# Hybrid decoder block: merge, recurrence, projections and output dealt out over 16 attention steps, w_out streamed, P*V with queries on partitions

## What was changed

The order of the phases is new. A chunk is now 16 attention steps, one for each half unit: scores of step k, then the transposes (even k) or P*V (odd k) of the unit before, then one share of everything else: projections of the chunk, a pair of recurrent tiles in three parts (`rx`, `gates`, `rec`), merges of chunk n-1, and in the last steps its output projection and the next chunk's input. The last unit's transposes and P*V run in the next chunk's first two steps. w_out is no longer resident: it is four more pieces of the stream. The exponential writes bf16 probabilities that are not divided; P*V now puts queries on partitions (16 matmuls of 64 columns for 4 of 512), the result is divided there (`yo`), gated (`yg`) and transposed back (new phase YT, 4 transposes and one ScalarE eviction). The attention gate is projected with tokens on partitions, from two pieces at a time. Buffers that shared memory are apart, some rings are shorter, `yga` is double. The parts of the diff that matter ("..." marks what is left out):

```diff
-NP = 34
+NP = 38
...
+        def rx(i):
+            yield "RX", n, 2 * i
+            yield "RX", n, 2 * i + 1
+            yield "CV", n, 2 * i
+            yield "CV", n, 2 * i + 1
+
+        def gates(i):
+            yield "CB", n, 2 * i
+            yield "GA", n, 2 * i
+            yield "CB", n, 2 * i + 1
+            yield "GA", n, 2 * i + 1
+
+        def rec(i):
+            yield "RG", n, 2 * i
+            yield "RS", n, i
+            yield "RG", n, 2 * i + 1
+            yield "RY", n, 2 * i
+            yield "RY", n, 2 * i + 1
...
+        proj = {
+            0: [("Q", n, 2), ("Q", n, 3)],
+            1: [("V", n, 0), ("V", n, 1), *rx(0)],
+            2: [("AG", n, 0), ("AG", n, 1), ("AG", n, 2), ("AG", n, 3), *gates(0)],
+            3: [*merge(0), *rec(0)],
+            4: [*merge(1), *rx(1)],
+            5: [("Q", n, 4), ("Q", n, 5), *merge(2)],
+            6: [*gates(1), ("Q", n, 6), ("Q", n, 7), *rec(1)],
+            7: [*merge(3), *rx(2)],
+            8: [*merge(4), *gates(2)],
+            9: [*merge(5), *rec(2)],
+            10: [("AG", n, 4), ("AG", n, 5), ("AG", n, 6), ("AG", n, 7)],
+            11: [*rx(3), *merge(6)],
+            12: [*gates(3), *merge(7), *ahead("Fs", 0, 1)],
+            13: [*rec(3), *out(0, 1)],
+            14: [*out(2), *ahead("Ft", 0, 1), *ahead("Fs", 2, 3), *out(3, 4)],
+            15: [*out(5, 6), *ahead("Ft", 2, 3), *out(7)],
...
+        for k in range(16):
+            u = k // 2
+            prev = (n, u - 1) if u else (n - 1, 7)
+            yield "S", n, k
+            if prev[0] >= 0:
+                if k % 2 == 0:
+                    yield "T", prev[0], 2 * prev[1]
+                    yield "T", prev[0], 2 * prev[1] + 1
+                else:
+                    yield "PV", prev[0], prev[1]
+                    if u == 0:
+                        yield "VP", n - 1, 0
+            yield from proj[k]
+            if prev[0] >= 0 and k % 2:
+                yield "YT", prev[0], prev[1]
+            if k == 7:
                 yield "KP", n, 0
         yield "KP", n, 1
...
-    yga = sb("yga", [128, 8, TC], BF16)
+    yga = [sb("yga%d" % i, [128, 8, TC], BF16) for i in range(2)]
-    PE_ = sb("probs", [128, 4, 4, 256], BF16)
-    PTM = sb("PTM", [128, 2, 4, 512], BF16)
-    AW = sb("AW", [128, 8, TC], F32)
+    probs = [sb("probs%d" % i, [128, 4, 258], BF16) for i in range(3)]
+    e2 = sb("e2", [128, 2, TC], F32)
+    yo = sb("yo", [128, 512], F32)
+    yg = [sb("yg%d" % i, [128, 512], BF16) for i in range(2)]
+    PTb = [sb("PT%d" % i, [128, 4, 512], BF16) for i in range(2)]
+    At = [sb("At%d" % i, [128, TC], F32) for i in range(2)]
+    sg = [sb("sg%d" % i, [128, TC], F32) for i in range(4)]
...
-                elif ph == "S" and i == 4 and ch + 1 < nch:
+                elif ph == "S" and i == 9 and ch + 1 < nch:
...
             def AG(ch, i):
-                project(("AG", ch, i), weights("AG", ch, i), i % 2, hT[ch % 2])
+                t0 = i % 4 * 128
+                wait_room(e, ("AG", ch, i))
+                for k in range(2):
+                    ws = weights("AG", ch, i, k)
+                    for d in range(8):
+                        ins = e.matmul(bank(("AG", ch, i))[:, k * 256:(k + 1) * 256], lhsT=hT[ch % 2][:, d, t0:t0 + 128],
+                                       rhs=ws[:, d, :], start=(d == 0), stop=(d == 7))
...
             def Tr(ch, k):
                 H = ch * 16 + k
-                e.wait_ge(S["nrm"], 4 * (H + 1))
...
                 for r in range(2):
                     c0 = (2 * p + r) * 64
-                    for kb in range(2):
-                        ins = e.matmul(bank(("PV", ch, u))[r * 64:(r + 1) * 64, :], lhsT=vbuf[:, b + kb, c0:c0 + 64],
-                                       rhs=PT(u)[:, r * 2 + kb, :], start=(kb == 0), stop=(kb == 1))
+                    for j in range(4):
+                        o0 = (4 * r + j) * 64
+                        for kb in range(2):
+                            ins = e.matmul(bank(("PV", ch, u))[:, o0:o0 + 64], lhsT=PT(u)[:, r * 2 + kb, j * 128:(j + 1) * 128],
+                                           rhs=vbuf[:, b + kb, c0:c0 + 64], start=(kb == 0), stop=(kb == 1))
+                ins.then_inc(S["tiles"], 1)
+
+            def YT(ch, u):
+                U = ch * 8 + u
+                e.wait_ge(S["yg"], U + 1)
+                wait_room(e, ("YT", ch, u))
+                bb = bank(("YT", ch, u))[:].bitcast(BF16)
+                for c in range(4):
+                    ins = e.transpose(bb[:, c * 128:(c + 1) * 128], yg[U % 2][:, c * 128:(c + 1) * 128], ident[:])
                 ins.then_inc(S["tiles"], 1)
...
                 wait_room(e, ("O", ch, k))
-                for m in range(8):
-                    ins = e.matmul(bank(("O", ch, k))[:], lhsT=mrg[:, m, tt * 128:(tt + 1) * 128], rhs=wo[:, m, hf * 512:(hf + 1) * 512],
-                                   start=(m == 0), stop=(m == 7))
+                for j in range(2):
+                    ws = weights("O", ch, k, j)
+                    for m in range(8):
+                        ins = e.matmul(bank(("O", ch, k))[:, j * 256:(j + 1) * 256], lhsT=mrg[:, m, tt * 128:(tt + 1) * 128],
+                                       rhs=ws[:, m, :], start=(m == 0), stop=(m == 7))
                 ins.then_inc(S["tiles"], 1)
...
-                        e.activation(out=SC[s][:, k, :], in_=SC[s][:, k, :], func=AF.Exp, scale=-1.0, bias=nm[s][:, k:k + 1],
-                                     accum_out=den[s][:, k:k + 1]).then_inc(S["ex"], 1)
+                        e.activation(out=P(H)[:, k, 0:257], in_=SC[s][:, k, :], func=AF.Exp, scale=-1.0, bias=nm[s][:, k:k + 1],
+                                     accum_out=den[U % 2][:, c:c + 1]).then_inc(S["ex"], 1)
...
+                elif ph == "YT":
...
+                    e.activation(out=yga[ch % 2][:, 4 * p:4 * p + 4, b * 128:(b + 1) * 128],
+                                 in_=bank(("YT", ch, i))[:].bitcast(BF16)[:, 0:512].rearrange("p (j q) -> p j q", j=4),
+                                 func=AF.Identity).then_inc(freed(("YT", ch, i)), 1)
...
-                elif ph == "N":
-                    H = ch * 16 + i
...
-                        e.tensor_scalar(out=P(H)[:, k, :], in0=SC[s][:, k, 0:256], scalar1=rden[s][:, k:k + 1], scalar2=None,
-                                        op0=ALU.mult).then_inc(S["nrm"], 1)
...
                 elif ph == "PV":
-                    p, b = i // 4, i % 4
+                    p, b, U = i // 4, i % 4, ch * 8 + i
+                    e.wait_ge(S["ex"], 8 * (U + 1))
+                    if U >= 2:
+                        wait_read(e, ("PV", (U - 2) // 8, (U - 2) % 8))
+                    e.reciprocal(out=rden[U % 2][:], in_=den[U % 2][:]).then_inc(S["rc"], 1)
+                    e.wait_ge(S["rc"], U + 1)
                     wait_tile(e, ("PV", ch, i))
-                    for j in range(4):
-                        wait_read(e, ("AG", ch, 4 * p + j))
-                    if ch and i == 0:
-                        wait_tile(e, ("mo", ch - 1, 15))
-                    e.scalar_tensor_tensor(out=yga[:, 4 * p:4 * p + 4, b * 128:(b + 1) * 128],
-                                           in0=bank(("PV", ch, i))[:].rearrange("p (j q) -> p j q", j=4), scalar=0.5,
-                                           in1=AW[:, 4 * p:4 * p + 4, b * 128:(b + 1) * 128], op0=ALU.mult,
-                                           op1=ALU.mult).then_inc(freed(("PV", ch, i)), 1)
+                    if U:
+                        e.wait_ge(S["yg"], U)
+                    e.tensor_tensor(out=yo[:].rearrange("p (a b) -> p a b", a=8), in0=bank(("PV", ch, i))[:].rearrange("p (a b) -> p a b", a=8),
+                                    in1=rden[U % 2][:].rearrange("p (a b) -> p a b", b=1).broadcast_to([128, 8, 64]),
+                                    op=ALU.mult).then_inc(freed(("PV", ch, i)), 1)
+                    wait_read(e, ("PV", ch, i))
+                    wait_read(e, ("AG", ch, i))
+                    if U >= 2:
+                        wait_tile(e, ("YT", (U - 2) // 8, (U - 2) % 8))
+                    e.scalar_tensor_tensor(out=yg[U % 2][:], in0=yo[:], scalar=0.5, in1=sg[i % 4][:], op0=ALU.mult,
+                                           op1=ALU.mult).then_inc(S["yg"], 1)
                     n = ch * 8 + i
```

More of the change, by code:

```diff
@@ L35 @@
 DC_HBA, DC_HBX, DC_HBG, DC_S, DC_HS, DC_NSINK = 0, 8, 16, 32, 40, 48
-P_RX, P_RG, P_K, P_V, P_Q, P_AG, P_ML, P_MO = 0, 4, 8, 9, 10, 14, 18, 26
+P_K, P_Q, P_V, P_RX, P_AG, P_RG, P_ML, P_MO, P_O = 0, 1, 5, 6, 10, 14, 18, 26, 34
 SEMS = """setup_v setup_a identf ident tiles bank0 bank1 bank2 bank3 bank4 bank5
- ld_pv ld_gpre ld_gpost ld_dmask ld_wga ld_wgx ld_wo
- ws0 ws1 ws2 ws3 ws4 ws5 xt0 xt1 xres0 xres1 xres2 st0 st1 st2
+ ld_pv ld_gpre ld_gpost ld_dmask ld_wga ld_wgx
+ ws0 ws1 ws2 ws3 ws4 ws5 xt0 xt1 xres0 xres1 st0 st1
  ssf rs1 rstf h
  xrh cst cv0 cva cvb_ cv cvb a e2 w hm u y hst tg ygr
```

(163 more changed lines are left out.)

122 lines of the change are left out of this document (37 added, 85 removed).

## What the kernel has to compute

```
h = rms_norm(x, pre_norm_g)
rnn_x | rnn_gate | q | k | v | attn_gate | merge_logits = h @ w_in     # widths 1024 1024 1024 256 256 1024 2048
c = causal_depthwise_conv(rnn_x, conv_w, conv_b)                       # 4 taps
y_rnn = rg_lru(c, ...)           # block-diagonal gates r, i; a = exp(-8 r softplus(-lam)); h_t = a h_(t-1) + sqrt(1 - a^2) (i c)
br_rnn = (y_rnn * silu(rnn_gate)) @ w_rnn_out
scores = q @ k^T / 8 + alibi, masked to the last 128 keys              # 16 query heads, 4 key heads, head width 64
m = max(rowmax(scores), sink); p = exp(scores - m)
probs = p / (sum(p) + exp(sink - m))
y_attn = probs @ v
br_attn = (y_attn * silu(attn_gate)) @ w_attn_out
merged = g_rnn * br_rnn + g_attn * br_attn                             # g = sigmoid(merge_logits + b)
x = x + rms_norm(merged @ w_out, post_norm_g)
```

## Baseline

| | before |
|---|---|
| median of 3 runs (lowest to highest) | 2055.68 us (2054.8 to 2056.29) |
| profiled execution | 2053.13 us |
| its span on the slowest core (cores: 2044.7 to 2051.6) | 2051.6 us |
| mean granted TensorE clock of the cores | 0.880 to 0.883 |
| busy: TensorE, weight loads, VectorE, ScalarE, GpSimd | 1427.8, 640.6, 1070.9, 947.9, 414.3 us |
| first matmul that uses a streamed weight starts at | 175.98 us |
| first and last of the 16 K evictions of ScalarE start at | 266.5 and 1852.4 us |
| division of the probabilities on VectorE, 512 instructions, 349 ns each | 146.3 us |

### One profiled run, no edit

How to read it: one execution, slowest core, us unless ns; L and a number is a source line. 1 busy time by engine, 2 the same in 40 slices (tenths; PEclk the granted TensorE clock), 3 DMA queues, 4 the chain that set the end, 5 groups by cost and what they waited for, 6 DMA issues and landing times.

```text
span 2051.6 us, 30327 instructions; the slowest of 8 cores (2044.7 to 2051.6 us)
## 1 busy us (share of the span) xinstructions
PE 1427.8 (70%) x7168; PEld 640.6 (31%) x7168; DVE 1070.9 (52%) x2766; ACT 947.9 (46%) x2084; POOL 414.3 (20%) x591
## 2 busy tenths in 40 slices
PE   0002566897759865997659864997669874997688
PEld 0001132343224422443224432443224432443233
DVE  1001566466655576456655575456654665466733
ACT  1001555455544654465444654465545654455422
POOL 2000310142013400251013400251014300241011
PEclk9998787799779986899779986999879986999889
DMA  9999121145114521244114521244114421343133
GB/s 139 124 116 165 56 93 63 52 135 174 52 46 141 173 91 54 94 154 144 52 50 136 175 92 54 90 151 151 52 62 146 163 93 41 113 151 117 52 104 113
DMA packets 54956, 216.72 MB, mean 106 GB/s; under 512 B 6368, under 2 KB 6368, under 8 KB 54112
## 3 DMA queue, kind: packets, MB, share of 16 engines
q1 hardware_dynamic: 53568, 194.33, 28.9%
q0 software_dynamic: 1216, 20.45, 8.4%
HBM read 218.42 MB, written 34.60 MB: 123 GB/s over the span
## 4 chain that ended last, share of the span: by engine, by line
PE 40%; issue 18%; DVE 15%; ACT 12%; another core or an unknown queue 5%; DMA 5%; POOL 4%; DVEq 1%; ACTq 1%; POOLq 0%; SPq 0%
PE bk L374 27%; PE bk L481 7%; DMA xt<-x 5%; DVE probs L761 4%; DVE cacc L692 4%; ACT SC L624 3%; PE bk L440 3%; POOL cacc L850 2%; ACT PTM L644 1%; ACT AW L579 1%; DVE SC L745 1%; DVE AW L719 1%; PE sbk L428 1%; ACT AW L573 1%
## 5 line engine op out<-in xcount | busy, mean ns | idle before, releaser
L374 PE MATMUL bk<-hT,wring 128*128 128x512 bf16 x3200 | 791.6, 405 | 113.0 <-DMA wring<-scr 113.0
L374 PEld LDWEIGHTS bk<-hT,wring 128*128 128x128 bf16 x3200 | 323.5, 103 | 534.1 <-issue 217.4
L624 ACT ACTIVATE SC<-SC,nm 128x257 f32<-128x257 f32 x512 | 254.3, 498 | 361.0 <-DVE nm L745 360.6
L440 PE MATMUL bk<-ident,probs 128*128 128x128 bf16 x1024 | 107.0, 268 | 316.6 <-DVE probs L761 316.6
L692 DVE SCALAR_TENSOR_TENSOR cacc<-xr,pv,cacc 128x512 f32<-128x512 f32 x192 | 144.3, 751 | 216.0 <-POOL cacc L850 201.7
L745 DVE CUSTOM_DVE_ANT_0 SC<-sbk,dmask_sb,dc 128x256 f32<-128x256 f32 x512 | 216.9, 480 | 61.6 <-PE sbk L428 61.5
L440 PEld LDWEIGHTS bk<-ident,probs 128*128 128x128 bf16 x1024 | 81.2, 120 | 343.3 <-issue 343.3
L555 ACT ACTIVATE xr<-bk 128x512 f32<-128x512 f32 x64 | 38.2, 598 | 273.4 <-PE bk L374 273.4
L761 DVE TENSOR_SCALAR probs<-SC,rden 128x256 bf16<-128x256 f32 x512 | 146.3, 349 | 26.2 <-DVE rden L754 23.1
L481 PE MATMUL bk<-wo,mrg 128*128 128x512 bf16 x512 | 151.1, 454 | 2.5 <-POOL mrg L879 2.5
L879 POOL TENSOR_TENSOR mrg<-PTM 128x512 bf16<-128x512 f32 x64 | 81.1, 1268 | 273.2 <-DVE PTM L792 273.2
(11 more groups left out here) (79 smaller groups left out, 1762.1 us busy)
## 6 DMA issues: line engine op xcount, KB each, us to landing
wring<-scr SPq DMA_DIRECT2D x272, 512.0 KB, 4.7
xt<-x SPq DMA_DIRECT2D x32, 512.0 KB, 6.1
xres<-x SPq DMA_DIRECT2D x32, 512.0 KB, 7.0
out<-xres SPq DMA_DIRECT2D x32, 512.0 KB, 2.9
scr<-wP POOLq DMA_DIRECT2D x3, 2048.0 KB, 112.9
scr<-wP POOLq DMA_DIRECT2D x8, 512.0 KB, 29.6
scr<-wP POOLq DMA_DIRECT2D x1, 4096.0 KB, 171.4
scr<-wP POOLq DMA_DIRECT2D x3, 1024.0 KB, 65.0
```

The source lines that it names most:

```text
L374: ins = e.matmul(bank(key)[:], lhsT=ws[:, d, j * 128:(j + 1) * 128], rhs=rhs[:, d, :], start=(d == 0), stop=(d == 7))
L440: ins = e.transpose(bb[:, c0:c0 + 128], P(H)[:, i, kb * 128:(kb + 1) * 128], ident[:])
L624: e.activation(out=SC[s][:, k, :], in_=SC[s][:, k, :], func=AF.Exp, scale=-1.0, bias=nm[s][:, k:k + 1], accum_out=den[s][:, k:k + 1]).then ...
```

## Timing with the edit

The edit cost 5.4% of the run time.

The changed kernel is slower: 2169.07 us median (2163.29 to 2209.38, 4 runs) against 2055.35 us, a ratio of 1.0542 with a 95% interval of 1.0512 to 1.0571. The profiled execution took 2166.96 us, its span is 2165.3 us on the slowest core.

The account below looks back on a forecast made before the run. The prediction took TensorE to bound the kernel, by its waits and clock rather than its work. Its terms, 176 + 150 + 7 x 188 + 85, gave 1727 us; it predicted 1735 us, range 1650 to 1870.

Parts of the forecast that it names:

- The transposes' wait for the divided probabilities: Attention stretch: transposes wait 316.6 us for divided probabilities; exponentials placed a step ahead, with projections between, were to remove this.
- neither bounds: Steady chunk: VectorE falls from 134 to some 118 us, ScalarE rises to 123; neither sets the chunk's time.
- A chunk's matmuls come to 169 us at full clock: TensorE, each chunk: 129 us projections and output, about 32 us other work, plus added P*V, YT and half-width costs.
- P*V's short matmuls: P*V, each chunk: 128 short matmuls cost 9.8 us instead of 8 x 0.63, at 0.61 us for eight transposes.
- At the dense stretch's 93% the chunk takes 182 us; I allow 188 for in-order waits.: Steady chunk: about 169 us of work at the old dense stretch's 93% gives 182 us; 188 allows for in-order waits.
- 19 us for waits and clock: Steady chunk: the allowance between about 169 us of matmul work at full clock and the 188 us forecast.
- The clock would be nearly full: TensorE in steady chunks: work priced at full clock, 218 ns a matmul, where the old attention stretch had clock 0.76.
- The start stays, at 176 us, and chunk 0 takes 150 us.: Kernel start: first weight arrives at 176 us, behind the casts; chunk 0, without merges, takes 150 us instead of some 210.
- The tail: Kernel end: the last merge and output take 85 us.
- The four terms of the prediction: Whole kernel: start 176, chunk 0 150, seven chunks of 188, last merge and output 85; in all 1727 us.
- The way to slower: Each of 16 steps exposes its chain at clock 0.76: 240 us a chunk, about 2150 us; chance of slower 0.06.

## Review

### Why the change made the kernel slower, and why the prediction was wrong

The kernel became slower (2169.07 us against 2055.35) mainly because the new order puts the recurrent gates' matmuls into TensorE's fixed list before ScalarE has cast their input. TensorE stands there for 235.5 us (47.8 before the change). With only the list altered, so that the casts come one step ahead of the gate matmuls, the kernel took 2006.65 us, 162 us less; with the gate matmuls fed from other data and not waiting for the casts at all it took 2001.01 us (one run). The second cause is one residual buffer fewer: with three again (and one buffer for the scaled output) it took 2112.03 us, 57 us less. With both edits it took 1947.64 us, so all the rest of the change together, with its other waits, is a gain of 108 us. Both causes and this gain are shown by runs.

The prediction, step by step:

- *The transposes' wait for the divided probabilities, 316.6 us, goes.* Right: no such row is left.
- *VectorE falls from 134 to 118 us a chunk, ScalarE rises to 123; neither bounds.* The loads are right (120.3 and 120.6 us in the window of one chunk). "Neither bounds" was wrong in effect: both take their work in one fixed order, and TensorE waits for where they are in it, not for their load. That ScalarE was idle for half of the chunk did not help a cast that stood behind four exponentials and an eviction.
- *A chunk's matmuls come to 169 us at full clock.* About right: 171.21 us of busy time in a chunk with both edits, at clock 0.92 (1135 of its 1152 matmuls are in the trace). P*V's short matmuls cost nothing extra at full clock, where 4.8 us a chunk were put down for them: I had priced them as transposes, 76 ns each, and they took 40 (0.64 us for 16). Where they ran at half clock, behind the gates, 16 took 1.04 us; over the whole changed kernel P*V was busy for 52.3 us, against 42.8 before.
- *"At the dense stretch's 93% the chunk takes 182 us; I allow 188 for in-order waits."* This is the step that failed. (The dense stretch is one of the kernel before, with 83.86 us of matmuls in 90 us.) From K projection to K projection over three chunks the changed kernel takes (1108.22 - 391.09) / 3 = 239 us, and 240.7 on average over the seven; seven chunks at 52.7 us each over the 188 are 369 of the 434 us by which the prediction missed. Its 19 us for waits and clock were borrowed from a stretch that held merges and recurrence and almost no softmax (4 exponentials in 90 us). Taking that level over to a mixture that puts attention into every step had no row behind it. The two edits bring the chunk to 211 us, and the transposes put first take another 48.4 us off the kernel: so a large part of the missing saving is the order inside the steps. The 1899.27 us reached that way are still 164 us above the forecast.
- *The clock would be nearly full, which the sum at full clock takes for granted.* It was 0.857, lower than the 0.88 before. At the gates, TensorE ran at 2.4 GHz until the first wait of a pair, 3.69 us in the pair shown (granted clock 1.00) and at 1.2 GHz behind it (0.50): 0.58 us for a gate matmul that takes 0.38, and 9.40 us for 32 projections that take 7.07, the first of them at the low level. With the second wait of each pair removed, 2.40 us each and 78 us in all, the kernel took 2070.70 us; its profiled span is 96.5 us shorter, 21.1 us of it in busy time for the same 9216 matmuls. The Trainium skill has this in "TensorE: Matmul & The Clock Gate", section "HAM oscillation — how this bites in real kernels", for short bursts of matmuls between waits for DMA; the trace agrees, with ScalarE in the DMA's place.
- *The start stays, at 176 us, and chunk 0 takes 150 us.* The first projection did start at 166.15 us, but the next weights came at 201.16; chunk 0 took 190 us, to 391.09, with eight waits at the gates and little to fill them with. That is 25 and 40 us of the miss; why the second weights came later than in the kernel before was not tested. The tail, from about 2076 us on, took 89 us for the 85 predicted. (The four terms of the prediction sum to 1727 us; 1735 was put down.)
- *The way to slower: each step exposes its chain of scores, softmax, P*V, attention gate and transposes, at a clock of 0.76 all through, 240 us a chunk and 2150 us.* The number is near what was measured, 240.7 us a chunk and 2169.07 us; slower was given 6 in 100. That the number fits so well is partly luck: the largest wait was for the casts of the recurrent gates, which that chain doesn't hold, and the clock was 0.857. That engines walking one list in order expose such waits was right, and that two-deep buffers cost something was right of the residuals, a buffer that it had not in view.

The same Trainium skill page, section "Architectural detail: the array is 16× 32×32, not 1× 128×128", says that ScalarE and VectorE take their instructions strictly first in, first out. ScalarE's timeline agrees: the second cast of a pair, whose input VectorE had finished at 953.70 us, started at 966.19 us, only after the three functions on the first gates' results, the first of which had itself waited 0.93 us for TensorE.

Still open: what sets the 211 us of a chunk with both edits (188 were predicted), of which about 37 us are TensorE's waits in thirteen rows, none over 10 us. The run with the transposes first shows that they partly replace one another.

### What to carry to other kernels

When phases are dealt out evenly over one list that all engines follow, ask for each phase where its input stands in the lists of the other engines, not how busy those engines are. A producer and its consumer belong a step apart, with a step's other work between; a pair written as cast, use, cast, use makes the second cast wait for the first use. A wait that is "only" on TensorE costs more than its length once it pulls the clock down, and a buffer given up to make room should be one whose reload doesn't pass through a store.

### What the runs showed of the hardware that was not expected

Sixteen matmuls of 64 columns, each with a weight load of its own, took 0.64 us, 40 ns each, at full clock, as long as four of 512 columns with 64 weight columns (0.63 us). Removing 78 us of waits of 2.40 us, each of which followed closely on a longer one, shortened the profiled span by 96.5 us. A store of a 512 KB tile and the load that must follow it took 5.55 and 4.19 us, one behind the other, in the middle of the kernel.
